# Host-side block layout for three weight matrices in a fused transformer-layer kernel

## The diff under test

The host stores `w_in`, `w_out` and `w1` so that each block of 512 columns is one contiguous array of 128 partitions by 16 x 512 values. Where a partition's part of a block was 16 runs of 2 KB, it is one run of 32 KB. Destinations, issue order, waits and sizes are the same; `w_ada` and `w2` are as before.

```diff
-    w_in = din("w_in", [D, 3072])
+    w_in = din("w_in", [6, 128, 16 * 512])
...
-    w_out = din("w_out", [D, D])
-    w1 = din("w1", [D, DFF])
+    w_out = din("w_out", [4, 128, 16 * 512])
+    w1 = din("w1", [NB, 128, 16 * 512])
...
         def pool_w(e, s, src):
-            e.dma_start(out=WB[s], in_=src.rearrange("(k p) n -> p k n", p=128)).then_inc(l_wb[s], 16)
+            e.dma_start(out=WB[s], in_=src.rearrange("p (k n) -> p k n", k=16)).then_inc(l_wb[s], 16)
...
-                    pool_w(e, 1, w_in[:, 5 * 512:6 * 512])
+                    pool_w(e, 1, w_in[5])
...
-                        e.dma_start(out=WOF, in_=w_out[:, 0:512].rearrange("(k p) n -> p k n", p=128)).then_inc(l_wof, 16)
+                        e.dma_start(out=WOF, in_=w_out[0].rearrange("p (k n) -> p k n", k=16)).then_inc(l_wof, 16)
...
-                pool_w(e, b % 2, w1[:, b * 512:(b + 1) * 512])
+                pool_w(e, b % 2, w1[b])
...
+    blocks = lambda w: A(np.asarray(w).reshape(16, 128, -1, 512).transpose(2, 1, 0, 3).reshape(-1, 128, 16 * 512))
...
-        w_in=A(w_in[0]), qkg=A(np.broadcast_to(gains[None], (128, 4, 128))),
-        w_f=A(w_fourier[0]), w_out=A(w_out[0]), w1=A(w_mlp1[0]), w2=A(w_mlp2[0]),
+        w_in=blocks(w_in[0]), qkg=A(np.broadcast_to(gains[None], (128, 4, 128))),
+        w_f=A(w_fourier[0]), w_out=blocks(w_out[0]), w1=blocks(w_mlp1[0]), w2=A(w_mlp2[0]),
```

More of the change, by code:

```diff
@@ L1139, in pool_tokens @@
                 if p == 5:
-                    pool_w(e, 0, w_in[:, 4 * 512:5 * 512])
+                    pool_w(e, 0, w_in[4])
                 pool_ada(e, 1, p, ADA1[p % 3], l_ada[p % 3])
@@ L1144, in pool_tokens @@
                 if p == 5:
-                    pool_w(e, 1, w_in[:, 5 * 512:6 * 512])
+                    pool_w(e, 1, w_in[5])
                 pool_ada(e, 0, p, ADA1[p % 3], l_ada[p % 3])
             e.wait_ge(p_v, NT)
-            pool_w(e, 0, w_in[:, 3 * 512:4 * 512])
+            pool_w(e, 0, w_in[3])
         def pool_gains(e, u):
@@ L1178, in pool_qk @@
                     e.wait_ge(p_shp, 1)
-                    pool_w(e, 1, w_in[:, 0:512])
+                    pool_w(e, 1, w_in[0])
                 for _ in range(K4_TICKS[t] if cb == 3 else 0):
@@ L1187, in pool_qk @@
                     e.wait_ge(p_qk, NT)
-                    pool_w(e, 0, w_in[:, 512:1024])
+                    pool_w(e, 0, w_in[1])
                 if cb == 2 and t == 6:
@@ L1194, in pool_qk @@
                     e.wait_ge(p_qk, NT + 8)
-                    pool_w(e, 1, w_in[:, 1024:1536])
+                    pool_w(e, 1, w_in[2])
                 if t == 7 and cb == 1:
                     e.wait_ge(p_qk, NT + 16)
-                    pool_w(e, 0, w_in[:, 4 * 512:5 * 512])
+                    pool_w(e, 0, w_in[4])
             pool_xb(e, NQK - 1)
@@ L1231, in pool_mlp @@
             e.wait_ge(p_adb, 24)
-            pool_w(e, 1, w_out[:, 512:1024])
-            pool_w(e, 0, w_out[:, 1024:1536])
+            pool_w(e, 1, w_out[1])
+            pool_w(e, 0, w_out[2])
             e.wait_ge(p_o, 8)
@@ L1237, in pool_mlp @@
             e.wait_ge(p_o, 16)
-            pool_w(e, 1, w_out[:, 1536:2048])
+            pool_w(e, 1, w_out[3])
             e.wait_ge(p_o, 24)
-            pool_w(e, 0, w1[:, 0:512])
+            pool_w(e, 0, w1[0])
             e.wait_ge(p_o, 32)
-            pool_w(e, 1, w1[:, 512:1024])
+            pool_w(e, 1, w1[1])
             e.wait_ge(d_oacc, 64)
```

## The program it belongs to

```python
mod_lat = silu(c) @ w_ada + b_ada                  # six parts of 2048
h = modulate(rmsnorm(x, g1), sh1, sc1)
q, k, v, u = split_proj(h @ w_in)                  # w_in 2048 x 3072
q = rope(rmsnorm(q)); k = rope(rmsnorm(k))
attn = latent_attention(q, k, v, kc, vc)           # kc, vc from the context
four = fourier_mix(u, w_f)
x = x + gt1 * (concat([attn, four]) @ w_out)       # w_out 2048 x 2048
h2 = modulate(rmsnorm(x, g2), sh2, sc2)
a = relu(h2 @ w1)                                  # w1 2048 x 8192
x = x + gt2 * ((a * a) @ w2)
return rmsnorm(x, final_norm_g)
```

## Baseline

| What | Value |
|---|---|
| median of the timed runs | 1750.81 us |
| profiled execution, its own time | 1747.83 us |
| span of its slowest core | 1746.3 us |
| TensorE matmul busy | 1575.0 us (90%) |
| VectorE busy | 722.3 us (41%) |
| ScalarE busy | 569.7 us (33%) |
| GpSimd busy | 429.4 us (25%) |
| GpSimd's DMA queue, share of 16 engines' time | 51.7% |
| SyncE's DMA queue, share of 16 engines' time | 7.9% |
| `w_in` load, 2 MB of bf16, issue to landing | 19.7 us, x7 |
| `w_out` load, 2 MB of bf16 | 23.6 us, x4 |
| `w1` and the other 2 MB MLP loads | 16.8 us, x24 together with the 8 `w2` loads of that size |

### Its profile

The page is one execution under the profiler, slowest core; times in us unless marked ns, Lnnn a source line. Parts: engine busy times, 40 slices in busy tenths (PEclk is TensorE's granted clock), DMA queues, the critical chain, the costliest instruction groups (busy, mean ns, idle before and its releaser), DMA issues.

```text
span 1746.3 us, 26133 instructions; the slowest of 8 cores (1730.3 to 1746.3 us)
## 1 busy us (share of the span) xinstructions
PE 1575.0 (90%) x9252; PEld 786.4 (45%) x9252; DVE 722.3 (41%) x1127; ACT 569.7 (33%) x936; POOL 429.4 (25%) x250
## 2 busy tenths in 40 slices
PE   0289888985799999999999999999999999999997
PEld 0145343432466666544544444444444444444443
DVE  0167587774123222264433333333333333333326
ACT  1055343332588888402621111111111211111133
POOL 1000134444000000040033133421434123431330
PEclk9989999997899999999999999999999999999999
DMA  9999988466692869826532535356353654436524
GB/s 177 192 271 203 152 132 148 70 98 112 117 169 53 145 119 156 203 49 96 85 61 49 97 58 87 58 88 94 52 93 53 97 81 64 77 68 97 93 53 169
DMA packets 92396, 189.38 MB, mean 108 GB/s; under 512 B 4080, under 2 KB 65264, under 8 KB 88560
## 3 DMA queue, kind: packets, MB, share of 16 engines
q0 software_dynamic: 78064, 142.65, 51.7%
q1 hardware_dynamic: 14208, 45.06, 7.9%
HBM read 321.95 MB, written 8.39 MB: 189 GB/s over the span
## 4 chain that ended last, share of the span: by engine, by line
PE 71%; DMA 15%; DVE 6%; issue 3%; ACT 2%; POOL 2%; DVEq 0%; POOLq 0%; SPq 0%; ACTq 0%
PE psum L670 24%; PE psum L651 22%; DMA arena<-w_ada 6%; PE psum L505 5%; PE psum L629 5%; PE psum L520 5%; DMA arena<-w 3%; DMA arena<-x_own 2%; PE psum L466 2%; DMA arena<-selr 2%; PE psum L386 2%; DMA arena<-rope 2%; PE psum L403 1%; POOL arena L1228 1%; DVE arena L947 1%
## 5 line engine op out<-in xcount | busy, mean ns | idle before, releaser
L1101 DVE TENSOR_TENSOR arena<-psum,arena 128x512 f32<-128x512 f32 x480 | 309.0, 686 | 542.9 <-PE psum L670 542.5
L651 PE MATMUL psum<-arena 128*128 128x512 bf16 x2048 | 451.6, 379 | 1.4 <-DMA arena<-w 1.4
L670 PE MATMUL psum<-arena 128*128 128x512 bf16 x2048 | 451.5, 379 | 0.8 <-POOL arena L1228 0.8
L1228 POOL TENSOR_TENSOR arena<-arena 128x2048 bf16<-128x2048 bf16 x64 | 261.4, 4107 | 243.6 <-DMA arena<-w 243.6
L651 PEld LDWEIGHTS psum<-arena 128*128 128x128 bf16 x2048 | 200.2, 98 | 243.0 <-issue 2.4
L670 PEld LDWEIGHTS psum<-arena 128*128 128x128 bf16 x2048 | 200.1, 98 | 242.9 <-issue 2.7
L814 ACT ACTIVATE arena<-psum 128x512 f32<-128x512 f32 x128 | 75.3, 589 | 664.3 <-PE psum L651 664.3
L785 ACT ACTIVATE arena<-psum 128x768 bf16<-128x768 f32 x288 | 227.9, 810 | 72.5 <-PE psum L505 63.4
L466 PE MATMUL psum<-arena 128*128 128x512 bf16 x672 | 156.8, 388 | 7.8 <-DVE arena L898 7.8
L505 PE MATMUL psum<-arena 128*128 128x384 bf16 x576 | 142.0, 328 | 6.8 <-DVE arena L939 3.7
L520 PE MATMUL psum<-arena 128*128 128x129 bf16 x1728 | 145.9, 221 | 0.3 <-ACT arena L785 0.3
(11 more groups left out here) (107 smaller groups left out, 962.4 us busy)
## 6 DMA issues: line engine op xcount, KB each, us to landing
arena<-w_ada POOLq DMA_DIRECT2D x48, 1024.0 KB, 13.1
arena<-w POOLq DMA_DIRECT2D x24, 2048.0 KB, 16.8
arena<-x_own SPq DMA_DIRECT2D x16, 1024.0 KB, 16.9
arena<-w_in POOLq DMA_DIRECT2D x7, 2048.0 KB, 19.7
arena<-w POOLq DMA_DIRECT2D x8, 1536.0 KB, 13.2
arena<-x_oth SPq DMA_DIRECT2D x8, 1024.0 KB, 10.7
arena<-w_out POOLq DMA_DIRECT2D x4, 2048.0 KB, 23.6
out<-arena SPq DMA_DIRECT2D x16, 512.0 KB, 3.0
```

What stands on the lines that cost most here:

```text
L651: ins = e.matmul(PS(a_item(b, j, tg) % 4), lhsT=WB[b % 2][:, kc, j * 128:(j + 1) * 128], rhs=h2T[:, kc, tg * 512:(tg + 1) * 512], start=kc ...
L670: ins = e.matmul(PS(b0 + ci), lhsT=A2T[b % 2][:, j, t * 128:(t + 1) * 128], rhs=W2C[b % 2][j][:, cb * 512:(cb + 1) * 512], start=n == 0, s ...
L1101: e.tensor_tensor(out=ACC[t][:, ca], in0=PS(b0 + ci), in1=ACC[t][:, ca], op=ALU.add).then_inc(d_bacc, 1)
L1228: e.tensor_tensor(out=W2C[b % 2][j], in0=W2C[b % 2][j], in1=GT2, op=ALU.mult).then_inc(g_w2, 1)
```

## On the chip

The edit hardly moved the run time (+0.5%).

The kernel after takes 1760.62 us (median of 20 runs), against 1752.08 us for the kernel before beside it. The ratio is 1.005, with a 95% interval of 1.0031 to 1.007: slower by about 9 us. In some executions of either kernel one die runs at a lower clock and the time is far longer; they stand in the medians but not in the ratios.

A forecast was written before the change was run, and what follows sets the result against it. TensorE was taken as busy 90% of the span, with waits left to shorten only in the head and the Q/K stage. 1750.8 - 1 (head) - 1 (Q/K stage) gave about 1749 us, range 1736 to 1764.

The forecast's parts named there:

- The MLP and the output projection gain nothing: MLP and output projection: `w1` and `w_out` loads may shorten at no gain; the MLP's weight-load waits total 1.4 us.
- The head gains about 1 us: Head, where TensorE waits 77.2 us for `w_ada` and one `w_in` block shares the queue: 1 us saved, perhaps nothing.
- Long runs save 1.9 us on a block: Bound from MLP rates, 137 against 156 GB/s: 2.1 MB in 13.4 us in place of 15.3.
- a slightly shorter block takes perhaps 1 us off: Q/K stage: a shorter `w_in` block trims TensorE's 14.2 us wait through L1163 by perhaps 1 us.
- the strongest way to the slower side: Q/K stage: small loads held some 6 us more at four `w_in` loads, half absorbed: 12 us, 1763 us; slower 0.23.
- small loads sooner or later: Q/K stage: 32 KB runs may yield later to the other queue, 1763 us, or sooner, up to 14.2 us gone, 1737 us.

## Afterwards

### Why the prediction was wrong

The forecast was 1749 us, a gain of 2 us; the change cost about 9 us (1760.62 against 1752.08 us, ratio 1.005 [1.0031, 1.007]). The measured time lies within the range of 1736 to 1764 us, but the sign was wrong.

**The main cause: the small rotary-table loads of the Q/K stage wait behind the 32 KB runs of `w_in`.** GpSimd multiplies each rotary table before it does the add that TensorE's next transpose needs, so a late table stops TensorE. With 32 KB runs, a rotary load that meets a `w_in` block landed in 14.69 us in place of 8.30 us, that is together with the block in place of 8.6 us before it, and TensorE's wait for GpSimd's add rose from 13.6 to 23.0 us as a mean over the cores. The Q/K stage grew from 193.6 to 202.6 us. With `w_in` alone back in its old rows the kernel took 1749.57 us and the stage 195.0 us; with `w_in` in contiguous blocks of 2 KB runs it took 1750.49 us; with the rotary loads left out, the old and the new layout had nearly the same stage, 173.3 and 174.0 us.

The 9.0 us are a mean over the eight cores, and one core of each pair pays for them in the end. The other one, which ends the stage first, gets 8 to 17 us back at the start of attention, where its TensorE waits 5.0 to 9.4 us for a table instead of 15.0 to 22.9. So the mean span over the cores rose by 1.9 us only, but the time is that of the slowest core, whose span rose by 12.2 us in the profiled executions.

The Trainium skill, page "DMA: Bandwidth & Descriptors", section "Queues, rings and completion order", says that each DMA engine takes turns between queues and drains a whole packet of one queue before it switches. The trace agrees for the long runs. The block's 2.10 MB went as 144 packets in place of 2064, and a rotary load has 144 packets too. If the two queues take turns packet by packet, the small load is through when the block is, and it landed within 0.2 us of it (370.0 against 369.8 us). For the short runs it doesn't explain the size: turns of one packet would have the small load through after 144 of the block's 2064 packets, 1.4 us of its 19.4 (an estimate from these counts), and it took 8.30 us. No run here shows what holds it there.

Point by point:

- *The MLP and the output projection gain nothing, since TensorE doesn't wait for their weights.* Right. From the start of the output projection to the end it takes 1023.0 us before and 1023.3 after, as a mean over the cores (2.7 us less on the slowest). With `w_out` and `w1` in blocks and `w_in` in rows the time was within its error of the kernel before.
- *The head gains about 1 us.* Right in size, but not shown to come from the layout: the Q/K stage begins at 217.4 in place of 218.4 us as a mean over the cores, and with `w_in` back in its old rows it began at 217.3 us.
- *Long runs save 1.9 us on a block: 137 GB/s for short runs against 156 for the longer rows of `w2`.* Mis-read. In both windows the other core of the pair was loading too, at 118 and 132 GB/s. Where it was not, `w1` moved at 190 GB/s in short and at 210 in long runs, and `w2` at 215: 11.0 against 10.0 us for 2.1 MB, 1.0 us saved. It mattered little, as TensorE doesn't wait for these loads.
- *In the Q/K stage a slightly shorter block takes perhaps 1 us off.* This is the step that failed. It took the small load to be held for the same share of a shorter block. But the long runs changed that share: the small load no longer gets through ahead of the block, it lands with it. In place of -1 us the stage measured +9.0 us.
- *The small loads wait behind the 32 KB runs for most of a block, 6 us more at each of four blocks, half absorbed: 12 us, 1763 us.* This was named as the strongest way to the slower side, and it is what happened. As a mean over the cores GpSimd's longest wait for a table changed by +4.1, -1.2, +5.3 and +4.1 us at the four blocks (6.66 to 13.43 us at the third on the slowest core), 12.3 us in all, and 9.0 us of it reached the stage. At the second block the table came nearly with the block before too (0.3 us behind it to 2.9 us ahead), so there the wait had little room to grow, and it didn't.

The error was to set the two outcomes, small loads sooner or later, against each other as if they were equal. The profile before already leaned one way: behind each of the four `w_in` blocks, and behind two of the groups of `w_ada` loads, GpSimd stood 5.3 to 7.6 us for a rotary table. A large load was not left for a small one at once even with short runs. That long runs could only make this worse was an argument, not a measurement; the runs bore it out.

### What to carry to other kernels

Before merging the short runs of a large load into long ones, look for small loads on another queue that are in flight beside it and that an engine waits for. The large load gets somewhat quicker by itself (190 to 210 GB/s here), but if nobody waits for it that is worth nothing, and the small one pays: with 32 KB runs it landed only with the large one. Here `w_out` and `w1` could take the long runs at no cost that could be measured, and `w_in` could not. And before comparing the rates of two loads, look at what the other core of the pair moves in the same stretch.

### What the runs showed beyond that

The small loads cost far more than the wait that names them. Leaving them out took 20 us off the Q/K stage of the kernel before and 1.4% off its time, though the waits for GpSimd's add came to 13.6 us. On core 1 the stage fell from 195.9 to 172.4 us; of these 23.5 us, 14.2 were TensorE's named waits for the add, and the Q/K projection's matmuls took 3.6 us less (153.2 in place of 156.8) at a mean granted clock of 0.99 in place of 0.97. What the rest is was not tried apart.

With 32 KB runs the two cores of a pair (0 and 1, 2 and 3, and so on) drift apart. Over the timed runs their spans differ by 21 us on average in the kernel after and by 8 us in the kernel before; with `w_in` alone in 32 KB runs by 21 us, in 8 KB runs by 17 us, and with 2 KB runs in contiguous blocks by 7 us. In the profile the lead arises in two steps. In the Q/K stage core 2 ends at 412.0 us and core 3 at 422.0 us. Then comes TensorE's wait for the selector table (L588), which shares the engines with the loads that begin attention; of the kernel after, core 2, its issue to landing:

```profile
arena<-selr SPq DMA_DIRECT2D x1, 256.0 KB, 13.3
```

On core 2 of the kernel before it is this:

```profile
arena<-selr SPq DMA_DIRECT2D x1, 256.0 KB, 30.0
```

The core that leads begins these loads while its neighbour is still in the Q/K stage: 237 GB/s from 415 to 425 us on core 2 after, beside 42 on core 3, and 150 GB/s in the same stretch before, beside 161. Its TensorE waits 6.2 us for the table in place of 22.9. The core behind, core 3, waits 21.6 us (16.7 before), and the cores behind set the time: the mean span over the cores rose by 1.9 us only (from 1739.7 to 1741.5), that of the slowest by 12.2. The Trainium skill, page "DMA: Bandwidth & Descriptors", section "Bandwidth", says that with both cores of a memory domain streaming each gets roughly half. The trace agrees: in the kernel after a `w1` block moved at 210 GB/s (median) where the other core of the pair moved under 30 GB/s, and at 177 where that one moved over 80, with 354 for both together, so half each. No run here took one core of a pair away.
